# Router logits from unnormed rows, with the scale applied last, and new orders of splitting and staging

**Profile.** The page is one execution under the profiler, slowest core; times in us unless marked ns, Lnnn a source line. Parts: engine busy times, 40 slices in busy tenths (PEclk is TensorE's granted clock), DMA queues, the critical chain, the costliest instruction groups (busy, mean ns, idle before and its releaser), DMA issues.

```text
span 1659.9 us, 23894 instructions
## 1 busy us (share of the span) xinstructions
PE 1630.4 (98%) x7892; PEld 1340.8 (81%) x7892; DVE 1388.6 (84%) x1679; ACT 1122.3 (68%) x1393; POOL 109.4 (7%) x209
## 2 busy tenths in 40 slices
PE   8999999999999999999999999999999999999997
PEld 6877778888879778888888888888888888888885
DVE  6868777787677666889989989989989989989987
ACT  4666554443455564678778778778778778778785
POOL 0030010000002101720000000000000000000000
PEclk9999999999999999999999999999999999999999
DMA  9975547777559444699999999999999999999992
GB/s 380 360 277 196 211 164 295 302 269 266 199 223 386 153 153 153 238 380 357 360 373 365 359 374 363 362 369 362 376 368 371 361 369 364 355 371 368 368 376 112
DMA packets 74014, 514.85 MB, mean 310 GB/s; under 512 B 9108, under 2 KB 10333, under 8 KB 12254
## 3 DMA queue, kind: packets, MB, share of 16 engines
q1 hardware_dynamic: 72226, 508.64, 80.3%
q0 software_dynamic: 1152, 4.19, 0.7%
q10 hardware_dynamic: 572, 1.18, 0.2%
HBM read 511.88 MB, written 2.11 MB: 310 GB/s over the span
## 4 chain that ended last, share of the span: by engine, by line
PE 87%; DVE 5%; ACT 4%; issue 3%; POOL 1%; DMA 0%; DVEq 0%; ACTq 0%; POOLq 0%
PE ps L1464 26%; PE ps L1466 26%; PE ps L1465 26%; DVE wlo L333 2%; PE ps L1763 2%; ACT whi L325 1%; ACT vals L741 1%; DVE raw L342 1%; PE ps L1624 1%; DVE qk L1061 1%; PE ps L1937 0%; PE ps L1486 0%; PE ps L1510 0%; PE ps L1964 0%; PE ps L1644 0%
## 5 line engine op out<-in xcount | busy, mean ns | idle before, releaser
L333 DVE TENSOR_TENSOR wlo<-raw,whi 128x1024 fp32r<-128x1024 f32 x864 | 1011.4, 1221 | 148.0 <-ACT whi L325 147.6
L325 ACT ACTIVATE whi<-raw 128x1024 fp32r<-128x1024 f32 x864 | 863.8, 1053 | 205.5 <-PE ps L1466 197.6
L1464 PE MATMUL ps<-whi,hhi 128*128 128x512 f32 x1552 | 617.6, 398 | 3.1 <-DVE wlo L333 3.1
L1466 PE MATMUL ps<-wlo,hhi 128*128 128x512 f32 x1552 | 605.2, 390 | 0.0
L1465 PE MATMUL ps<-whi,hlo 128*128 128x512 f32 x1552 | 604.8, 390 | 0.0
L1464 PEld LDWEIGHTS ps<-whi,hhi 128*128 128x128 f32 x1552 | 291.4, 188 | 68.0 <-DVE wlo L333 4.8
L1466 PEld LDWEIGHTS ps<-wlo,hhi 128*128 128x128 f32 x1552 | 291.3, 188 | 62.4
L1465 PEld LDWEIGHTS ps<-whi,hlo 128*128 128x128 f32 x1552 | 291.7, 188 | 59.6 <-issue 2.1
L1464 PE MATMUL ps<-whi,ohi 128*128 128x512 f32 x432 | 173.3, 401 | 1.1 <-DVE olo L996 1.1
L1466 PE MATMUL ps<-wlo,ohi 128*128 128x512 f32 x432 | 168.9, 391 | 0.0
L1465 PE MATMUL ps<-whi,olo 128*128 128x512 f32 x432 | 168.4, 390 | 0.0
(11 more groups left out here) (229 smaller groups left out, 1124.8 us busy)
## 6 DMA issues: line engine op xcount, KB each, us to landing
raw<-in_w_moe SPq DMA_DIRECT2D x336, 1024.0 KB, 6.8
raw<-in_w_pre_moe SPq DMA_DIRECT2D x98, 1024.0 KB, 4.9
raw<-in_w_mod_units SPq DMA_DIRECT2D x48, 1024.0 KB, 7.2
x<-in_x SPq DMA_DIRECT2D x2, 512.0 KB, 4.2
bias<-dist_scratch SPq DMA_DIRECT2D x1, 1024.0 KB, 8.6
xn_rows<-wide ACTq DMA_DIRECT2D x2, 512.0 KB, 4.6
out<-x SPq DMA_DIRECT2D x1, 512.0 KB, 2.6
out<-x SPq DMA_DIRECT2D x2, 256.0 KB, 2.0
```

The source lines that it names most:

```text
L325: nc.scalar.activation(whi[:, home(s), part], raw[:, slot(s), part], ACT.Copy).then_inc(hi_done, 1)
L333: nc.vector.tensor_tensor(wlo[:, home(s), part], raw[:, slot(s), part], whi[:, home(s), part].bitcast(F32), ALU.subtract).then_inc(lo_done, 1)
L1464: nc.tensor.matmul(out, a_hi, b_hi, start=first, stop=False, **kw)
L1466: return nc.tensor.matmul(out, a_hi, b_lo, start=False, stop=last, **kw)
```

**Starting point.**

| quantity | value |
|---|---|
| median of three runs | 1660.44 us |
| the profiled execution: its time / its span | 1661.65 / 1659.9 us |
| PE, DVE, ACT busy | 98%, 84%, 68% |
| share of PE in the chain that ended last | 87% |
| PE idle on `olo` (L1464 <- L996) | 1.1 us, in two waits |
| PE idle on `wlo` (L1464 <- L333) | 6.5 us, in eight waits |

**Computes.**

```python
def modulate_in(x, g_pre, shift, scale):
    return rms_norm(x, g_pre) * (1 + scale[:, None, :]) + shift[:, None, :]
def moe_swiglu(h, w_router, w1, w3, w2):
    logits = (h @ w_router).astype(jnp.float32)      # 8 per token
    top_v, top_i = lax.top_k(logits, TOP_K)
    ...
for l in range(DEPTH):
    mod = cond @ w_mod[l] + b_mod[l]
    sh_mix, sc_mix, gt_mix, sh_ffn, sc_ffn, gt_ffn = jnp.split(mod, N_MOD, axis=-1)
    h = modulate_in(x, g_mix_pre[l], sh_mix, sc_mix)
    y = hybrid_mixer(h, w_in[l], w_proj_sb[l], w_proj_moba[l], w_out[l], rel_bias)
    x = residual_out(x, y, g_mix_post[l], gt_mix)
    h = modulate_in(x, g_ffn_pre[l], sh_ffn, sc_ffn)
    y = swiglu(...) if l % 2 == 0 else moe_swiglu(h, w_router[0], ...)
    x = residual_out(x, y, g_ffn_post[l], gt_ffn)
```

**Modification.** In the first stage, for steps 1 to 7, VectorE splits the weights of a step before it makes the tokens' low part, where it did it after. In layer 1 the router takes the residual rows `x` transposed, before they are divided by their rms. Its weights are multiplied by the scale ahead of time (`wrA`), the product of shift and weights is summed to a row of offsets (`off`), and the logits are multiplied by 1/rms and get the offsets at the end, on VectorE. The moves out of the transposes' banks become one instruction for four blocks. Fewer matmuls without use run between the chunks (6 for 20), and none of the 9 behind the logits. In unit 20 of both mixers VectorE finishes the last attention pair before it splits weights. In the last transition some splits change places. An addition of EPS is merged into the one before it.

```diff
@@ vector engine: first_norm @@
-                    if k == 0:
-                        split_lo(dve, 0, halves=(0,))
+                    split_lo(dve, k, halves=(0, 1) if k else (0,))
                     dve.wait_ge(hhi_done, k + 1)
                     dve.wait_ge(eb_done, k + 1)
                     nc.vector.tensor_tensor(hlo[:, k, :], eb[:, k % 2, 0:S], hhi[:, k, :].bitcast(F32), ALU.subtract)\
                         .then_inc(hlo_done, 1)
-                    split_lo(dve, k, halves=(0, 1) if k else (1,))
                     if k == 0:
+                        split_lo(dve, 0, halves=(1,))
@@ scalar engine: hidden_a; vector engine: hidden_b alike with tensor_copy of blocks 4 to 7 @@
+                act.wait_ge(xT_done, 4 * n + 2 * c + 1)
+                if n == 3:
+                    nc.scalar.activation(h32[:, 0:4, c * P:(c + 1) * P],
+                                         bank[T_BANK[n][c]].rearrange("p (k t) -> p k t", k=4), ACT.Copy).then_inc(h32a, 4)
+                    return
@@ vector engine: transition(q), n = q + 1 @@
-                coefficients(n)
+                if n < 3:
+                    coefficients(n)
...
                 split_lo(dve, s0, halves=(0,))
+                if n == 3:
+                    hidden_b(n, 0)
                 normed(n, 0)
                 split_lo(dve, s0, halves=(1,))
-                hidden_b(n, 0)
+                if n < 3:
+                    hidden_b(n, 0)
...
                 residual(q, 1)
...
-                normed(n, 1)
-                hidden_b(n, 1)
+                    normed(n, 1)
+                    hidden_b(n, 1)
+                else:
+                    split_lo(dve, s0 + 1, halves=(0,))
+                    hidden_b(n, 1)
+                    split_lo(dve, s0 + 1, halves=(1,))
+                    normed(n, 1)
@@ vector engine: new @@
+            def router_weights():
+                coefficients(3)
+                dve.wait_ge(wr_in, 16)
+                dve.wait_ge(ab_done, AB[3] + 1)
+                def wide(v):
+                    return v.rearrange("p (k e) -> p k e", e=1).broadcast_to([P, KC, E])
+                link(nc.vector.tensor_tensor(wrA[:], wr[:], wide(modT[:, SH[3]:SH[3] + KC]), ALU.mult))
+                link(nc.vector.tensor_reduce(wsum[:], wrA[:].rearrange("p k e -> p e k"), AX, ALU.add))
+                nc.vector.tensor_tensor(wrA[:], wr[:], wide(A[:]), ALU.mult).then_inc(wsum_done, 1)
@@ vector engine: mixer @@
+                    if u == 20:
+                        attention(2 * u)
                     if u > 1 if l else u >= FIRST - LEAD:
                         stream_lo(dve, base + u + LEAD)
-                    attention(2 * u)
+                    if u != 20:
+                        attention(2 * u)
                     attention(2 * u + 1)
+                    if l and u == 18:
+                        router_weights()
+                    if l and u == 21:
+                        dve.wait_ge(off_ps, 1)
+                        nc.vector.tensor_copy(off[:], bank[7][:, 0:E]).then_inc(off_sb, 1)
@@ vector engine: ahead of the choice of experts @@
+            dve.wait_ge(rstd_done, C * 4)
+            for c in range(C):
+                links[0] += 1
+                nc.vector.scalar_tensor_tensor(lg[:, c, :], bank[4][:, c * E:(c + 1) * E], rstd[:, c:c + 1], off[:], ALU.mult,
+                                               ALU.add).then_inc(dve_link, 1)
@@ tensor engine: transposes(n, c); mixer(1), u == 21 @@
-                pe.wait_ge(xn_done, C * n + c + 1)
+                if n == 3:
+                    pe.wait_ge(x_done, C * 2 + c + 1)
+                else:
+                    pe.wait_ge(xn_done, C * n + c + 1)
+                rows_of = x if n == 3 else xn
...
+                                pe.wait_ge(wsum_done, 1)
+                                nc.tensor.matmul(bank[7][:, 0:E], ones[:], wsum[:], start=True, stop=True)\
+                                    .then_inc(off_ps, 1)
@@ tensor engine: the router @@
             for c in range(C):
                 if c:
-                    keep_busy(20)
+                    keep_busy(6)
                     transposes(3, c)
                 for k in range(KC):
-                    pe.wait_ge(h32b if k >= 4 else h32a, KC * 2 + 4 * c + k % 4 + 1)
-                    ins = nc.tensor.matmul(bank[4][:, c * E:(c + 1) * E], h32[:, k, c * P:(c + 1) * P], wr[:, k, :],
+                    pe.wait_ge(h32b if k >= 4 else h32a, KC * 2 + 4 * c + 4)
+                    ins = nc.tensor.matmul(bank[4][:, c * E:(c + 1) * E], h32[:, k, c * P:(c + 1) * P], wrA[:, k, :],
                                            start=k == 0, stop=k == KC - 1)
             ins.then_inc(lg_done, 1)
-            keep_busy(9)
```

More of the change, by code:

```diff
@@ L146, in build @@
         wr = sb("wr", [P, KC, E])
+        wrA = sb("wrA", [P, KC, E])
+        wsum = sb("wsum", [P, E])
+        off = sb("off", [P, E])
         ids = sb("ids", [P, E])
@@ L260, in build @@
         lg_done = sem("lg_done")
+        wsum_done = sem("wsum_done")
+        off_ps = sem("off_ps")
+        off_sb = sem("off_sb")
         rexp_in = sem("rexp_in")
@@ L510, in hidden_a @@
             def hidden_a(n, c):
+                act.wait_ge(xT_done, 4 * n + 2 * c + 1)
[3 more added lines that the diff above has]
+                    return
                 if c == 0:
                     act.wait_ge(ab_done, AB[n] + 1)
-                act.wait_ge(xT_done, 4 * n + 2 * c + 1)
                 for k in range(4):
@@ L533, in transition @@
                 square_x(n, 0)
+                if n == 3:
+                    hidden_a(n, 0)
                 split_hi(act, s0, halves=(1,))
@@ L537, in transition @@
                     square_y(q, 2)
-                hidden_a(n, 0)
                 if n < 3:
+                    hidden_a(n, 0)
                     hidden_hi(n, 0, 0)
@@ L545, in transition @@
                 split_hi(act, s0 + 1, halves=(1,))
-                if n == 3:
-                    split_hi(act, s0 + 2)
+                split_hi(act, s0 + 2)
                 square_x(n, 1)
-                if n < 3:
-                    split_hi(act, s0 + 2)
                 hidden_a(n, 1)
@@ L856, in hidden_b @@
             def hidden_b(n, c):
+                dve.wait_ge(xT_done, 4 * n + 2 * c + 2)
+                if n == 3:
+                    nc.vector.tensor_copy(h32[:, 4:KC, c * P:(c + 1) * P],
+                                          bank[T_BANK[n][c] + 1].rearrange("p (k t) -> p k t", k=4)).then_inc(h32b, 4)
+                    return
                 dve.wait_ge(ab_done, AB[n] + 1)
-                dve.wait_ge(xT_done, 4 * n + 2 * c + 2)
                 for k in range(4, KC):
@@ L930, in transition @@
                 gated_y(q, 3)
+                if n < 3:
+                    split_lo(dve, s0 + 1, halves=(1,))
                 residual(q, 1)
-                if n == 3:
-                    split_lo(dve, s0 + 1, halves=(0,))
-                split_lo(dve, s0 + 1, halves=(1,))
                 if n < 3:
                     split_lo(dve, s0 + 2)
-                normed(n, 1)
-                hidden_b(n, 1)
+                    normed(n, 1)
[3 more added lines that the diff above has]
+                    hidden_b(n, 1)
+                    split_lo(dve, s0 + 1, halves=(1,))
+                    normed(n, 1)
                 if n < 3:
@@ L1140, in _ @@
             cnt = rt[:, 11, 0, :]
-            lg = bank[4][:, 0:C * E].rearrange("p (c e) -> p c e", c=C)
+            lg = rt[:, 5, :, :]
             def wide8(v):
@@ L1158, in _ @@
             dve.wait_ge(lg_done, 1)
+            dve.wait_ge(rstd_done, C * 4)
[3 more added lines that the diff above has]
+                                               ALU.add).then_inc(dve_link, 1)
+            dve.wait_ge(dve_link, links[0])
             first_of_largest(lg, m1, oh1)
@@ L1337, in inv_rms @@
             def inv_rms(done, src, at_col, *add):
-                for value in add:
-                    link(nc.gpsimd.tensor_tensor(src, src, value, ALU.add))
-                link(nc.gpsimd.tensor_scalar(src, src, EPS, None, ALU.add))
+                if add:
+                    link(nc.gpsimd.tensor_scalar(src, src, add[0], EPS, ALU.add, ALU.add))
+                else:
+                    link(nc.gpsimd.tensor_scalar(src, src, EPS, None, ALU.add))
                 nc.gpsimd.tensor_tensor(rstd[:, at_col:at_col + 1], src, nhalf[:, 0:1], ALU.pow).then_inc(done, 1)
@@ L1486, in transposes @@
                         ins = nc.tensor.transpose(bank[first + half][:, k * P:(k + 1) * P],
-                                                  xn[:, c, kk * P:(kk + 1) * P], ident[:])
+                                                  rows_of[:, c, kk * P:(kk + 1) * P], ident[:])
                     ins.then_inc(xT_done, 1)
@@ L1701, in mixer @@
                             pe.wait_ge(olo_done, 8 * l + 8)
+                            if l:
```

(6 more changed lines are left out.)

**Outcome.** New time over old: 0.9945, so faster.

The kernel after takes 1652.65 us (median of five runs, 1651.6 to 1652.98); the kernel before took 1660.44 us (1660.09 to 1663.1). The ratio is 0.9945, with a 95% interval of 0.9934 to 0.9956.

A forecast was written before the change was run, and what follows sets the result against it. The first contraction steps, paced by VectorE, and the router were taken to matter, TensorE issuing without pause elsewhere. 1660.4 less 6.8 (first stage), 0.8 (mixers) and 2.0 (router) gave about 1650.8 us, range 1647.0 to 1655.5.

The forecast's parts named there:

- VectorE sets the beat and idles 1.26 us in each step: First stage: steps repeat every 6.64 us, VectorE idling 1.26 us for ScalarE's value; covered, its step falls to about 5.4.
- Seven steps gain up to 1.1 us each, 6.8 us in all: First stage: steps 1 to 7 each give up to 1.1 us, together 7.7, counted as 6.8 us.
- The 5.53: First stage: TensorE becomes the next limit, its step of 42 matmuls taking 5.53 us at 38 matmuls in 5 us.
- The stage might be bound by DMA already: First stage, in the slower-kernel case: bound by DMA already, it gives nothing; slower by over 0.2% had chance 0.02.
- The waits for the attention's low part, 1.1 us, mostly go, and 0.3 comes back: Mixers: two waits for `olo`, 1.1 us together, mostly go; router's coefficients and a small matmul return some 0.3; sum counts 0.8.
- the forecast took TensorE to issue without a pause there: Outside the first contraction steps and the router, TensorE was said to issue without a pause; no size given.
- The chain from the residual to the logits gets 3.8 us shorter: Router: from chunk 1's residual to first work on the logits, 8.3 us falls to about 4.5, saving 3.8 us.
- Half of the gather runs at the lower clock, which leaves 2 us: Router: gather's first half runs at clock 0.50, costing 1.5 to 2 us more, so about 2 us gain remains.
- the missing nine rounds: Router: matmuls without use raised the clock before the gather; without them its first half runs low, 1.5 to 2 us more.
- The row that gave 3.84 us for the gather: Router: profile row of the kernel before, cited for a 3.84 us gather after the clock was led back up.
- The case for a slower kernel, 1662 us: First stage gives nothing; gather and first expert matmuls at half clock cost 4 us or more beyond router's saving; chance 0.02.

**Why the prediction was right in its sum and wrong in its parts.**

The prediction was 1650.8 us in a range of 1647.0 to 1655.5; measured were 1652.65 us. The main cause of the gain is the order in the first stage: VectorE now splits the weights while it would have waited 1.26 us for ScalarE's values in each step. With this edit alone on the kernel before, the time was 1656.72 us beside 1662.32 (ratio 0.9965); with this edit alone taken out of the kernel after, it was 1657.1 us, ratio 0.9979 where the whole change has 0.9945. The traces put most of the rest on the orders in the mixers and the first two transitions; the router, the headline of the change, gave nothing that the timed runs show when it was put alone on the kernel before.

- *VectorE sets the beat and idles 1.26 us in each step:* this was right. VectorE's step fell from 6.64 to 5.41 us (5.4 forecast), and TensorE became the limit.
- *Seven steps gain up to 1.1 us each, 6.8 us in all:* this was too much. From the first product to the first scores the two traces differ by 4.86 us, and the trace with this edit alone lies 5.67 us under before. TensorE's step is 5.70 us and not 5.53. The 5.53 came from a window of 5 us with 38 matmuls, but two of these had begun before it; 36 in 5 us would be 5.83. And only five steps had been held up in full: the first took TensorE 7.80 us, so that in the second it was still behind and had nothing to wait for. Five times 0.94 us is 4.7; the rest, up to the 5.67, depends on how many of the stage's first products ran slowly (21 in the kernel before, 13 with this edit alone). TensorE's idle time in the profile would have led astray the other way: in the first stage it was 3.4 us, 0.69 in each of five steps that each got 0.94 us shorter. The timed runs give 5.6 us both ways, with intervals wide enough for 4.8.
- *The stage might be bound by DMA already:* this rival was wrong: its rate rose from 367 to 413 GB/s between 30 and 65 us.
- *The waits for the attention's low part, 1.1 us, mostly go, and 0.3 comes back:* right in what goes, too small in size: the mixers are 0.78 and 0.53 us shorter, 1.3 together where 0.8 was forecast. The give-back was right: with the router's part alone the mixer of layer 1 took 0.37 us more. The first two transitions were not in the sum at all: the forecast took TensorE to issue without a pause there, but 1.6 us of its waits for the split lay in the second of them. The stretches that hold them are 0.75 and 1.20 us shorter. Before, ScalarE squared the second chunk's rows and only then split the next unit, and VectorE stood 1.10 us waiting for that split ahead of norming those rows; now the split comes first. With the old orders put back in mixers and transitions the kernel took 1655.59 us, and its trace was 3.1 us longer over these stretches; by the timed ratios it is 2.0 us, with intervals that overlap. What these orders leave, 0.3 us in each of the two transitions, may come from the merged addition, which no run tried alone.
- *The chain from the residual to the logits gets 3.8 us shorter:* right in size: 8.3 us became 4.2, so 4.1 shorter. But the change also put ScalarE's copy of the transposed rows of chunk 0 ahead of two splits. ScalarE waited 2.42 us for the transposes there, and the residual of chunk 1 came late; with that order as before it came 1.15 us earlier.
- *Half of the gather runs at the lower clock, which leaves 2 us:* this step failed. The gather did take 1.8 us more (5.66 for 3.84), and the later residual took another 1.15, so that the stretch from the first transposes for the router to the first product of expert 0 is only 1.48 us shorter in the trace. The timed runs don't show even that: with the router's part alone the ratio was 1.0003 (0.9993 to 1.0012). With the pauses of TensorE filled by 12 rounds of matmuls ahead of the second chunk's transposes and 12 behind the logits it was 0.9989 (0.998 to 0.9998), the stretch at 1.2 GHz ahead of the gather 3.4 us long instead of 10.2, and the gather 3.84 us instead of 5.25. From the second transposes to the first product of expert 0 passed 14.55 us instead of 16.29. So the lower clock and the pauses ahead of it cost some 2 us there; why the timed runs show some 1.5 us less gain than the traces stays open. The forecast also blamed the missing nine rounds; put back alone they changed nothing (1652.91 us, gather 5.24 us). TensorE had paused for 1.9 us ahead of them already, the clock had fallen 1 us before they began, and it stayed at 1.2 GHz all through them.
- The row that gave 3.84 us for the gather was itself one case of several: with the first stage's order changed alone, and not a line of the router, the gather took 5.27 us, since the stretch at half clock was 10 us and not 7.
- The case for a slower kernel, 1662 us, doesn't follow from its own terms: 4 us beyond what the router saves and nothing from the first stage, with 0.8 from the mixers, is 1663.6.

So two errors of about 2 us, each too hopeful (6.8 for 4.9 in the first stage, 2.0 for nothing that the timed runs show at the router), met about 2.5 us that were left out (2.0 in the transitions, 0.5 in the mixers). The sum came within 1.9 us of the time, but in good part by luck.

**What to carry to other kernels.**

Where two engines run in a repeated step, a step can gain only the difference between the present beat and the step of the engine that becomes the limit (6.64 less 5.70 us here), and only where that engine had really waited; its waits, one by one, tell which steps these are. Their idle time is not the saving (0.69 us shown, 0.94 won), since the ends of the matmuls are modelled. When a chain is made shorter around a pause of TensorE, read the granted clock behind it in more than one trace: a shorter chain with a longer pause can give much of it back. The mean granted clock of a run doesn't say where the time at the lower level lies. An engine that runs in order should not be given an instruction that waits for another engine ahead of work that is ready; such orders made 0.5 to 1.2 us in each transition here, to the good in two of them and to the bad in the third.

**What the runs showed of the hardware.**

Ahead of the first expert the lower clock came for stretches of quite different length at the same place: 7 us in the kernel before, 10 us in six of the others, 13.7 us with the old orders of mixers and transitions put back. With the router's part alone and TensorE's pauses filled, so that it paused for no more than 0.35 and 0.64 us on either side of the second transposes, 3.5 us of it were still there.

At the start of the first stage the profile of the kernel before grants TensorE the full clock, but its first 21 products of 256 columns are issued every 0.21 us, and the later ones every 0.12. In its timeline, with the window behind it:

```profile
17.51 0.41 PE L1464 MATMUL ps<-hhi,whi 128*128 128x256 f32 x1
17.73 0.41 PE L1465 MATMUL ps<-hhi,wlo 128*128 128x256 f32 x1
...
24.54 0.28 PE L1464 MATMUL ps<-hhi,whi 128*128 128x256 f32 x1
24.66 0.28 PE L1465 MATMUL ps<-hhi,wlo 128*128 128x256 f32 x1
```

```profile
17.00:19.00 2.00, 2.00 (x10) 2.00 (x10) 2.00 (x3) 1.56 (x2) 0.00 (x0) 1.00 1.03 430
```

The page "TensorE: Matmul & The Clock Gate" of the Trainium skill, section "Wait — 56ns, not 53.3ns?", gives the spacing of back-to-back matmuls as the number of columns over 1.2 GHz while cold; for 256 columns that makes 213 ns, an estimate from its formula. The spacing in the trace agrees with it, and the column for the clock, 1.00 there, does not. In the kernel after, and in two of the others, that column is at 1.00 there too. In the remaining five traces it is at 0.50 for 3.4 to 6.8 us there, and the slow products lie within that stretch. So at the start of a trace the spacing of the products tells more than the column.

The number of slow products differs, though the instructions of the stage are the same: 21 in the kernel before, 14 with the first stage's old order put back in the kernel after, and 23 with the router's part alone. The same page, section "What's actually happening", says that at its start one kernel runs a different number of matmuls at the lower level from run to run. These are different kernels with the same first stage, and as far as that goes they agree.

In the kernel before, the slow first products made TensorE's first step 7.80 us long and hid the wait in the second, which took 5.88. With 14 of them the first step took 7.17 us, and TensorE then waited 0.66 us, so that the two steps together took 13.69 us for 13.68: VectorE's beat sets the time there in both.
